# Where rows 2 to 5 of x are loaded, when rows are squared and turned, and when three w_ff slabs are asked for

**Profile.** The page is one execution under the profiler, slowest core; times in us unless marked ns, Lnnn a source line. Parts: engine busy times, 40 slices in busy tenths (PEclk is TensorE's granted clock), DMA queues, the critical chain, the costliest instruction groups (busy, mean ns, idle before and its releaser), DMA issues.

```text
span 924.6 us, 13870 instructions; the slowest of 8 cores (916.4 to 924.6 us)
## 1 busy us (share of the span) xinstructions
PE 865.8 (94%) x4839; PEld 422.9 (46%) x4930; DVE 401.6 (43%) x792; ACT 371.0 (40%) x698; POOL 135.4 (15%) x162
## 2 busy tenths in 40 slices
PE   2489999999999997999999999999999999999996
PEld 1255456555444443444444444444444444444442
DVE  1257746666444353546544415433324323243112
ACT  3362356666724455854533422333223322333101
POOL 3242047887400010000010000000000000000000
PEclk9999999999999999899999999999999999999999
DMA  9999969960696278252599943200132002210021
GB/s 175 213 241 157 138 89 140 140 92 2 80 207 98 73 154 187 92 114 91 97 197 206 210 112 114 69 1 24 69 114 69 1 24 92 90 46 1 1 92 69
DMA packets 53029, 96.60 MB, mean 104 GB/s; under 512 B 2768, under 2 KB 34912, under 8 KB 52960
## 3 DMA queue, kind: packets, MB, share of 16 engines
q0 software_dynamic: 37520, 42.99, 33.3%
q1 hardware_dynamic: 15440, 52.70, 16.9%
HBM read 121.89 MB, written 16.79 MB: 150 GB/s over the span
## 4 chain that ended last, share of the span: by engine, by line
PE 82%; DMA 8%; DVE 3%; issue 2%; POOL 2%; ACT 2%; SPq 0%; DVEq 0%; ACTq 0%; POOLq 0%
PE ps L874 23%; PE ps L910 21%; PE ps L804 10%; PE ps L609 7%; PE ps L826 5%; PE ps L815 5%; DMA xf<-x 3%; PE ps L894 3%; DMA ada_s<-ada_w 3%; PE ps L664 2%; PE ps L598 2%; DMA stE<-x1d 1%; DMA x1d<-xs 1%; PE ps L642 1%; DVE hT L1157 1%
## 5 line engine op out<-in xcount | busy, mean ns | idle before, releaser
L910 PE MATMUL ps<-w,hidden 128*128 128x512 bf16 x876 | 193.8, 379 | 2.1 <-DVE tmp L1312 1.1
L874 PE MATMUL ps<-h2T,w 128*128 128x512 bf16 x753 | 165.5, 379 | 0.8
L910 PEld LDWEIGHTS ps<-w,hidden 128*128 128x128 bf16 x896 | 87.3, 98 | 104.9 <-issue 1.1
L1370 DVE TENSOR_TENSOR hidden<-relu 128x512 bf16<-128x512 f32 x128 | 87.7, 691 | 108.2 <-ACT relu L1105 108.2
L1105 ACT ACTIVATE relu<-ps 128x512 f32<-128x512 f32 x128 | 76.4, 597 | 137.6 <-PE ps L874 126.5
L874 PEld LDWEIGHTS ps<-h2T,w 128*128 128x128 bf16 x768 | 75.1, 98 | 90.6
L1034 ACT ACTIVATE junk<-ps 128x1024 bf16<-128x1024 f32 x32 | 32.7, 1023 | 189.5 <-PE ps L910 119.8
L1307 DVE RECIPROCAL stat<-stat 128x1 f32<-128x1 f32 x32 | 5.2, 164 | 198.7 <-ACT stat L1037 198.7
L804 PE MATMUL ps<-hT,gate_b 128*128 128x512 bf16 x250 | 61.4, 387 | 5.3 <-DVE esc L1338 4.8
L1062 ACT ACTIVATE esc<-ps,cc 128x512 f32<-128x512 f32 x64 | 42.2, 685 | 50.0 <-PE ps L804 49.8
L804 PE MATMUL ps<-hT,gate_a 128*128 128x512 bf16 x252 | 60.1, 379 | 0.2
(11 more groups left out here) (164 smaller groups left out, 1039.8 us busy)
## 6 DMA issues: line engine op xcount, KB each, us to landing
w<-w_ff POOLq DMA_DIRECT2D x16, 1024.0 KB, 17.5
xs<-x1d SPq DMA_DIRECT2D x24, 512.0 KB, 4.0
xf<-x SPq DMA_DIRECT2D x16, 512.0 KB, 9.4
xs<-x SPq DMA_DIRECT2D x16, 512.0 KB, 4.7
x1d<-xs SPq DMA_DIRECT2D x16, 512.0 KB, 3.0
out<-xs SPq DMA_DIRECT2D x16, 512.0 KB, 2.9
ada_s<-ada_w POOLq DMA_DIRECT2D x4, 1024.0 KB, 21.6
adaA<-ada_w POOLq DMA_DIRECT2D x4, 1024.0 KB, 11.5
```

The source lines that it names most:

```text
L874: ins = eng.matmul(ps[:, 4 + f % 2, :], lhsT=w1[s_][:, k, fo:fo + 128], rhs=h_t[:, k, :], start=k == 0, stop=k == 7)
L910: ins = eng.matmul(ps[:, yb + half, :], lhsT=hidden[f // 8][:, f % 8, tl * 128:(tl + 1) * 128], rhs=w2[s_][:, f % 4, half * 512:(half + 1) ...
L1370: eng.tensor_tensor(out=hidden[f // 8][:, f % 8, :], in0=relu_sc[min(b, 1)][f % 2][:], in1=relu_sc[min(b, 1)][f % 2][:], op=ALU.mult).then ...
```

**Timings so far.**

- median of 3 runs: 926.27 us (925.91 to 926.88)
- the profiled execution's own time: 926.18 us
- its span, slowest core: 924.6 us
- spans of the 8 cores: 916.4 to 924.6 us
- TensorE busy: 865.8 us, 94%
- VectorE, ScalarE, GpSimd busy: 401.6, 371.0, 135.4 us
- chain that ended last: PE 82%, DMA 8%, DVE 3%

**Task.**

```python
# BATCH 8, SEQ 2048, D_MODEL 1024, D_FF 4096, all f32
mod = silu(c) @ ada_w + ada_b
sh_m, sc_m, gt_m, sh_f, sc_f, gt_f = split(mod, 6)
h = rmsnorm(x, mix_pre_g) * (1 + sc_m) + sh_m
u_pool, q, k, v, g_ret, gate_logits = split(h @ w_in)          # 512 columns each, gates 2 x 1024
y_pool = pool_branch(u_pool, pool_w, pool_scale) @ w_branch_pool  # trailing-window means minus token
y_ret = (silu(g_ret) * groupnorm(retention(rope(q), rope(k), v))) @ w_branch_ret
gates = sigmoid(gate_logits + b_branch_gate)
x = x + gt_m * rmsnorm((gates[0] * y_pool + gates[1] * y_ret) @ w_out, mix_post_g)
h = rmsnorm(x, ffn_pre_g) * (1 + sc_f) + sh_f
out = x + gt_f * rmsnorm(square(relu(h @ w_ff1)) @ w_ff2, ffn_post_g)
```

**Patch.** Tiles 0 and 1 of x stay in SyncE's queue. Tiles 2 and 3, the constants `cb` and `cb2`, and tiles 4 and 5 go into GpSimd's queue behind u's weights, with a semaphore for each tile; tiles 6 to 15, the other constants and tables follow in SyncE's queue. GpSimd asks for slab 0 of ada_w after nine scaled tiles (before: eight), for slab 1 right behind it (before: after ten) and for g's weights after fourteen (before: twelve). ScalarE squares four tiles ahead of u's first product and the others by the new table XAFTER (before: eight ahead, then one after each product). Tiles 2 and 3 are turned after product 1, and later pairs by the changed table TAFTER. VectorE's multiplication by `am` is done for two tiles at a time instead of four. Slabs 0 and 1 of ada_w are multiplied after products 12 and 14 (before: 11 and 13), and VectorE's shift and first modulation come at tile 15, ahead of the pooled copy, instead of at tile 14 behind it. Of the w_ff slabs, w2_0 waits in addition for the 38th gate product and w2_2 for the 43rd.

```diff
@@ -86,7 +86,7 @@
 
 
 SEMS = (
-    "cc idb cb cf tabs poolw u g q k v ada0 ada1 ada2 ada3 adaA adaB xl0 xl1 xl2 xl3 scb eps "
+    "cc idb cb cf tabs poolw u g q k v ada0 ada1 ada2 ada3 adaA adaB xl0 xl1 xl2 xl3 xq2 xq3 xq4 xq5 scb eps "
     "act_sq act_rt dve_rs pool_xn pe_hT dve_hT pe_ada dve_mod dve_am dve_u dve_h dve_tab act_sin dve_pw "
     "pe_u act_u pe_pool dve_pl pe_g act_sg "
     "pe_qk dve_rope pool_rope pe_qkT act_qkT act_mod pe_v act_v pe_s dve_s pe_o pe_kv act_kv pool_S pool_R "
@@ -243,7 +243,8 @@
         xp = [at(f"xp{i}", TB + i * 4 * KB, [128, D], F32) for i in range(2)]
         XN0 = [xn[0], xn[1], xnE[0], xnE[1]]
 
-        TAFTER = {0: (4, 5), 1: (6, 7), 4: (8, 9), 5: (10, 11), 8: (12, 13), 9: (14, 15)}
+        TAFTER = {2: (4, 5), 3: (6, 7), 5: (8, 9), 7: (10, 11), 9: (12, 13), 11: (14, 15)}
+        XAFTER = {0: (4,), 1: (5, 6, 7), 2: (8,), 3: (9,), 4: (10, 11), 5: (12,), 6: (13,), 7: (14,), 8: (15,)}
         W2ORDER = (0, 2, 4, 1, 3, 6, 5, 7)
 
         YF = (4, 10, 16, 22)
@@ -294,20 +295,16 @@
 
             eng.dma_start(out=cc[:], in_=cc_d).then_inc(sem["cc"], 16)
             eng.dma_start(out=cb[:, 0:128], in_=cb_d[:, 0:128]).then_inc(sem["idb"], 16)
-            for t in range(4):
+            x_load(0)
+            x_load(1)
+
+            for t in range(6, NT):
                 x_load(t)
             eng.dma_start(out=cf[:], in_=cf_d).then_inc(sem["cf"], 16)
             eng.dma_start(out=pos_i[:], in_=pos_d).then_inc(sem["cf"], 16)
-
-            q.wait_ge(sem["ada1"], 16)
-            eng.dma_start(out=cb[:, 128:CB_N], in_=cb_d[:, 128:CB_N]).then_inc(sem["cb"], 16)
-            eng.dma_start(out=cb2[:], in_=cb2_d).then_inc(sem["cb"], 16)
-            for t in range(4, NT):
-                x_load(t)
-                if t == 9:
-                    eng.dma_start(out=poolT[:], in_=poolw_d).then_inc(sem["poolw"], 16)
-                    eng.dma_start(out=ct[:], in_=ct_d).then_inc(sem["tabs"], 16)
-                    eng.dma_start(out=maskT[:], in_=mask_d).then_inc(sem["tabs"], 16)
+            eng.dma_start(out=poolT[:], in_=poolw_d).then_inc(sem["poolw"], 16)
+            eng.dma_start(out=ct[:], in_=ct_d).then_inc(sem["tabs"], 16)
+            eng.dma_start(out=maskT[:], in_=mask_d).then_inc(sem["tabs"], 16)
 
             q.wait_ge(sem["gb1"], 16)
             q.wait_ge(sem["act_crow"], 1)
@@ -422,16 +419,26 @@
             ada_load(2)
             ada_load(3)
             load(u_s, slab(win_d, 0), "u")
-            for t in range(8):
+            def x_load(t):
+                eng.dma_start(out=xf[t % 4][:], in_=x_d[t * 128:(t + 1) * 128, :]).then_inc(sem[f"xq{t}"], 16)
+
+            x_load(2)
+            x_load(3)
+            eng.dma_start(out=cb[:, 128:CB_N], in_=cb_d[:, 128:CB_N]).then_inc(sem["cb"], 16)
+            eng.dma_start(out=cb2[:], in_=cb2_d).then_inc(sem["cb"], 16)
+            for t in range(2):
                 normed(t)
+                q.wait_ge(sem["pool_xn"], t + 1)
+                x_load(4 + t)
+            for t in range(2, 9):
+                normed(t)
+
             ada_load(0)
-            for t in range(8, 10):
-                normed(t)
             ada_load(1)
-            for t in range(10, 12):
+            for t in range(9, 14):
                 normed(t)
             load(g_s, slab(win_d, 2048), "g")
-            for t in range(12, NT):
+            for t in range(14, NT):
                 normed(t)
             load(q_s, slab(win_d, 512), "q")
             load(k_s, slab(win_d, 1024), "k")
@@ -549,8 +556,10 @@
             w1_load(0)
             q.wait_ge(sem["pe_gate"], 32)
             w1_load(1)
+            q.wait_ge(sem["pe_gate"], 38)
             q.wait_ge(sem["pe_br"], 32)
             w2_load(0)
+            q.wait_ge(sem["pe_gate"], 43)
             w2_load(2)
             q.wait_ge(sem["pe_gate"], 48)
             w1_load(2)
@@ -627,14 +636,14 @@
                 ins.then_inc(sem["pe_pool"], 1)
 
             q.wait_ge(sem["idb"], 16)
-            for t in range(4):
-                x_back(t)
+            x_back(0)
+            x_back(1)
             q.wait_ge(sem["scb"], 2)
             ada_slab(2, 7)
             ada_slab(3, 7)
             q.wait_ge(sem["u"], 16)
             for t in range(NT):
-                q.wait_ge(sem["dve_u"], t // 4 + 1)
+                q.wait_ge(sem["dve_u"], t // 2 + 1)
                 if t >= 2:
                     q.wait_ge(sem["act_u"], t - 1)
                 for k in range(8):
@@ -642,12 +651,15 @@
                     ins = eng.matmul(ps[:, t % 2, :], lhsT=hTa[t // 4 % 2][:, k, (t % 4) * 128:(t % 4 + 1) * 128],
                                      rhs=u_s[:, k, :], start=k == 0, stop=k == 7)
                 ins.then_inc(sem["pe_u"], 1)
+                if t == 1:
+                    x_back(2)
+                    x_back(3)
                 if t:
                     q.wait_ge(sem["cb"], 32)
                     pool(t - 1)
-                if t in (11, 13):
+                if t in (12, 14):
                     q.wait_ge(sem["dve_mod"], 1)
-                    ada_slab(t // 2 - 5, 7)
+                    ada_slab(t // 2 - 6, 7)
                 for t_ in TAFTER.get(t, ()):
                     x_back(t_)
             q.wait_ge(sem["g"], 16)
@@ -941,7 +953,11 @@
             q.wait_ge(sem["eps"], 2)
 
             def x_front(t):
-                q.wait_ge(sem[f"xl{t % 4}"], 16 * (t // 4 + 1))
+                if 2 <= t < 6:
+                    q.wait_ge(sem[f"xq{t}"], 16)
+                else:
+
+                    q.wait_ge(sem[f"xl{t % 4}"], 16 * (t // 4 + (t < 2)))
                 eng.activation(out=junk[:], in_=xf[t % 4][:], func=AF.Square,
                                accum_out=stat[:, 3 * t:3 * t + 1]).then_inc(sem["act_sq"], 1)
                 q.wait_ge(sem["act_sq"], t + 1)
@@ -955,16 +971,14 @@
                 ins.then_inc(sem[name], 1)
 
             for t in range(4):
-                x_front(t)
-            for t in range(4, 8):
                 x_front(t)
             for t in range(NT):
                 q.wait_ge(sem["pe_u"], t + 1)
                 if t >= 4:
                     q.wait_ge(sem["pe_pool"], t - 2)
                 eng.activation(out=u_tok[t % 4][:], in_=ps[:, t % 2, :], func=AF.Copy).then_inc(sem["act_u"], 1)
-                if t + 8 < NT:
-                    x_front(t + 8)
+                for t_ in XAFTER.get(t, ()):
+                    x_front(t_)
 
             for t in range(NT):
                 q.wait_ge(sem["pe_g"], t + 1)
@@ -1141,29 +1155,28 @@
                 eng.tensor_copy(out=hT[:, t // 4, :, (t % 4) * 128:(t % 4 + 1) * 128],
                                 in_=psb(4 + t % 2).rearrange("p (c n) -> p c n", c=8)).then_inc(sem["dve_hT"], 1)
 
-            def scaled(b):
-
-                q.wait_ge(sem["dve_hT"], 4 * b + 4)
-                if b >= 2:
-                    q.wait_ge(sem["pe_u"], 4 * b - 4)
+            def scaled(n):
+
+                q.wait_ge(sem["dve_hT"], 2 * n + 2)
+                if n >= 4:
+                    q.wait_ge(sem["pe_u"], 2 * n - 6)
+                cols = slice(n % 2 * 256, n % 2 * 256 + 256)
                 for c in range(8):
-                    ins = eng.tensor_scalar(out=hTa[b % 2][:, c, :], in0=hT[:, b, c, :], scalar1=am[:, c:c + 1],
+                    ins = eng.tensor_scalar(out=hTa[n // 2 % 2][:, c, cols], in0=hT[:, n // 2, c, cols], scalar1=am[:, c:c + 1],
                                             scalar2=None, op0=ALU.mult)
                 ins.then_inc(sem["dve_u"], 1)
 
             def modulated(b):
-                q.wait_ge(sem["dve_u"], b + 1)
+                q.wait_ge(sem["dve_u"], 2 * b + 2)
                 for c in range(8):
                     ins = eng.tensor_scalar(out=hT[:, b, c, :], in0=hT[:, b, c, :], scalar1=am[:, c:c + 1],
                                             scalar2=sm[:, c:c + 1], op0=ALU.mult, op1=ALU.add)
                 ins.then_inc(sem["dve_h"], 1)
 
-            for t in range(4):
-                x_rs(t)
-                if t >= 2:
-                    x_evac(t - 2)
-            x_evac(2)
-            x_evac(3)
+            x_rs(0)
+            x_rs(1)
+            x_evac(0)
+            x_evac(1)
             q.wait_ge(sem["cc"], 16)
             q.wait_ge(sem["pe_ada"], 2)
             eng.tensor_copy(out=modsb[:, 8:16], in_=ps[:, 7, 16:32].rearrange("p (k two) -> p k two", two=2)[:, :, 0]
@@ -1196,20 +1209,26 @@
                 eng.tensor_copy(out=pooledT[:, t // 4, :, (t % 4) * 128:(t % 4 + 1) * 128],
                                 in_=heads(ps[:, 2 + t % 2, :])).then_inc(sem["dve_pl"], 1)
 
-            for t in range(4, 8):
-                x_rs(t)
+            x_rs(2)
+            x_rs(3)
             for t in range(NT):
+                rows = list(XAFTER.get(t, ()))
+                if t == 1:
+                    x_evac(2)
+                    x_evac(3)
+                    x_rs(rows.pop(0))
+                    scaled(1)
```

(14 more changed lines are left out.)

**After the run.** The kernel now needs 0.51% less time.

The changed kernel takes 921.72 us (921.15 to 922.18, 4 runs) against 926.46 us of the kernel before, measured anew beside it (925.91 to 926.88, 4 runs): a ratio of 0.9949, 95% interval 0.9932 to 0.9966, or 4.7 us less. All times and ratios here are of executions in which neither half of the chip was slowed. The profiled execution took 921.15 us, with a span of 919.8 us on its slowest core.

A forecast was written before the change was run, and what follows sets the result against it. The prediction took TensorE's waits for transfers in the first 95 us as the limit: product 2 of u 8.6 us earlier, less 2.1 for turnings, less 0.5 to 1 for slow matmuls, leaves about 6; 920.5 us, range 917 to 924.5.

The forecast's parts named there:

- the w_ff slabs can move little: Late w_ff slab requests: little to gain, as TensorE idles only 1.3 us between 520 and 560 us.
- TensorE is then busy throughout: After the start of g's products: TensorE has no more idle time, so the gain of about 6 us carries to the end.
- u's weights land earlier: Kernel start: only x0 and x1 are ahead of u, whose weights are in at 28.5 us; first product before: 35.37.
- product 2 of u: Start of u's products: after tile 4's reciprocal, squaring, two copies and scaling, product 2 begins at about 39.5 us, before 48.13.
- the lead: Head start of product 2 of u over the kernel before: 8.6 us, before deductions of 2.1 and 0.5 to 1.
- if the later tiles keep pace: Rest of u's products: condition that later tiles of x arrive in time, so about 6 us remain at their end.
- the forecast of 6 us: End of u's products: about 6 us gained, from 8.6 less 2.1 less 0.5 to 1.
- the stall at g's start: Start of g's products: idle times of 2.0 and 0.6 us stay about as they are.
- The other side: Start: tiles land as slowly as before, product 2 no earlier than 48, later shift adds 2 us: 928; slower given 0.09.

**Why the prediction was right in its number and wrong in its reason.**

The prediction was 920.5 us (917 to 924.5), 5.8 us less than before; measured were 921.7 us, 4.7 less. That looks like a forecast with a slightly wrong size. It was luck: the gain came from the part of the change that the prediction set at about nothing, and the part that it set at 6 us gave none. Products of u are counted from 0 below.

- **The main cause.** The two waits that spread the requests for three w_ff slabs make the kernel faster. Put alone into the kernel before, they gave a ratio of 0.9935 (0.9915 to 0.9954), 921.0 us against 927.6; the rest of the change without them gave 1.0012 (0.9997 to 1.0026). The product of the two, 0.9947, agrees with the measured 0.9949. Before, the three slabs were asked for within 2.4 us at 330 us. A tile's store and reload of 512 KB through SyncE's queue, usually 3.0 and 5.6 us (medians), then took 10.5 and 12.0 us, one behind the other; ScalarE, in order, waited 9.9 us for the reload ahead of the next sigmoid, TensorE 4.8 us on the slowest core and 2.5 to 4.8 over the eight, and its matmuls behind the wait ran at 0.45 us each instead of 0.22. By the traces it is a matter of shared transfer engines: from 340 to 360 us all of them were busy (shares 1.07 and 1.02 before, 0.67 and 0.36 after). Whether the engines or the memory behind them set their pace, no run takes apart. One slab alone still stretched a store to 10.1 us, but then the reload behind it took 4.4 us, and TensorE did not wait. The Trainium skill, "DMA: Bandwidth & Descriptors", section "Issuing engines are not separate DMA queues", says that transfers run on the same 16 engines and interleave, whichever engine started them; this trace agrees, with the store's 10.5 us beside the slabs.
- **The step that failed first:** "the w_ff slabs can move little", argued from 1.3 us of idle TensorE between 520 and 560 us. That priced the moment at which the slabs are used and not the one at which they are asked for: the requests come at 330 us, the first product with a w_ff slab at 454 us, and the harm lies from 340 to 372 us. TensorE was busy for 54.8 of the 60 us from 340 and is now for 59.7. So the forecast's "TensorE is then busy throughout" was wrong too. The idle time of 520 to 560 us is the same after (38.71 us busy in both); its one wait of over 1 us, 1.1 us in both, is for VectorE. The page before had shown the place: a single 7 among the nines in TensorE's row, and the store and reload with 1% of the span each in the list of the chain by lines.
- **Right: u's weights land earlier.** The forecast put the first product of u at 28.5 us; it begins at 28.3 to 30.1 us over the cores, before at 34.2 to 35.4.
- **Too early: product 2 of u.** Forecast 39.5 us, measured 40.8 to 42.7 us. Tile 4 of x was to land at 34.6 us and did at 36.2 on the slowest core, and VectorE took its reciprocal ahead of the copies of tiles 2 and 3, as the prediction itself had seen. With those copies moved ahead of the reciprocals, product 2 begins at 38.5 to 40.2 us. The other end of the lead, product 2 in the kernel before, was read from one core: 48.13 us on the core shown, 47.2 in the mean of all, and 41.7 in the mean after. So the lead was 5.5 us and not 8.6.
- **The step that failed second:** "if the later tiles keep pace". They did not. ScalarE, which squares a tile between the copies of u's products, stood at the square of tile 13 until that landed at 64.8 us, and held the copy of product 7 behind it. TensorE waited for such copies for 2.2 to 4.1 us (0.9 to 2.9 before) and, on the slowest core, then took 3.4 us for product 9, twice the usual, at a granted clock of 0.50. Squaring tiles 13 to 15 one product later gave a ratio of 0.9923 (0.9906 to 0.9940) where the change has 0.9949; VectorE's copies ahead of the reciprocals gave 0.9913; both 0.9893 (0.9874 to 0.9913). Against the two waits alone (0.9935), the start then gives 0.4%, some 4 us, with intervals that leave 0 to 0.8%; the first product of g agrees, at 83.6 us in the mean with both and 87.4 in the kernel before. This is what the forecast of 6 us was worth once the two orders were mended.
- **Right: the stall at g's start** stays about as it was: 1.6 and 0.6 us of waiting after, 2.0 and 0.6 before.
- **The other side**, 928 us, was to come about if tiles of x landed as slowly as before, product 2 began no earlier than 48 us and the later shift added 2 us. The edits at the start alone took 928.5 us where the kernel before took 927.6, so the number is near, but not the way: product 2 began 5.5 us earlier than before. What holds of it is the slow tiles: on the slowest core tiles 13 to 15 took 9.4 to 12.4 us to land, before 8.0 to 8.2.

**What to carry to other kernels.**

A change of several parts needs a price for each part, taken from the stretch in which that part acts: find when the moved requests are issued, and look at the waits from there on. A burst of large loads that nothing needs soon can delay several small transfers in a row that an engine waits for in order, so spread such loads: a single one then slows one link of the chain and not all. And put an engine's work on data that may land late behind the work that others wait for.

A total that comes out as forecast doesn't confirm the reasons; each part run alone does.

**What the runs showed of the hardware.**

- Three slabs of 1024 KB, asked for within 2.4 us on the software queue, stretched a 512 KB store on SyncE's queue from a median of 3.0 us to 10.5 us and the load behind it from 5.6 to 12.0 us. One slab beside a store stretched it to 10.1 us, but the load behind that took 4.4 us.
- After a wait of 4.0 us TensorE's product of eight matmuls took 3.4 us instead of 1.7, at a granted clock of 0.50, the lower of its two levels (1.2 against 2.4 GHz). With the pooling and the turning around it, 6.2 us went where 3.5 us had done; so this wait cost some two thirds as much again as its own length.
- A tile that was 9.4 us on its way landed no sooner (9.3 us) when the second of two slabs beside it was asked for at 57.6 us instead of 52.4, still 7 us before the tile had landed.
